# A two-block network on one Trainium2 core: unused columns ahead of the matmul operands of eight stages

## The chip, the cores and the metric

The kernel runs on one core of one Trainium2 chip, as one program in one launch. The metric is device time in microseconds; what is quoted as the time of a kernel is the median of several executions.

## The reference, cut to what matters

Float32 throughout, 512 tokens of 1024 features. The first block is a hybrid of a linear recurrence and a convolution, followed by a product-key expert layer with 16384 experts. The second block has two layers, each with two feed-forward halves around an attention mixer. The parts that the change touches are products of activations with large weight matrices:

```python
def swiglu(h, w_gate, w_up, w_down):
    return (jax.nn.silu(h @ w_gate) * (h @ w_up)) @ w_down
...
for layer in range(DEPTH_2):
    x = x + 0.5 * swiglu(rms_norm_2(x, ffn1_norm[layer]), ffn1_w_gate[layer], ffn1_w_up[layer], ffn1_w_down[layer])
    ...
    x = x + mix
    x = x + 0.5 * swiglu(rms_norm_2(x, ffn2_norm[layer]), ffn2_w_gate[layer], ffn2_w_up[layer], ffn2_w_down[layer])
    if layer == N_A_LAYERS - 1:
        kv = rms_norm_2(x, kv_norm) @ w_kv
```

and, in the expert layer, the activations of all experts and the weighted sum of their output rows (`act = gelu(u @ x)`, `out = (gate * act) @ v`), which the kernel computes densely for 384 of the 512 tokens.

## The kernel before, in words

Features lie on the 128 partitions, tokens along the free dimension. A weight matrix comes as panels of 128 x 1024 float32 through a ring of four slots (`weight_ring`), loaded by the SyncE queue in a fixed order. To keep float32 accuracy with the faster `float32r` products, each panel is split in two: ScalarE copies it to `weight_high` in two halves (`split_high`, lines 250 and 252), and GpSimd subtracts that from the panel to give `weight_low` (`split_low_panel`, line 278). The activations are split in the same way into a high and a low tensor, ahead of their use.

`part_products` (lines 282 to 302) is the product of one panel: for each of its chunks of 128 weights it issues high x high (line 292) and high x low (line 293), and afterwards low x high for all chunks (line 299). With eight chunks that is 24 matmuls. The stationary operand is a 128 x 128 chunk of the weights, and the moving operand is one chunk of the activations: 512 float32r columns in most stages, and 384 in the expert layer (`DENSE_TOKENS`, tokens 128 to 511).

The moving operands are these tensors, each a [128 partitions, chunks, columns] float32r array, allocated as stages open and close and one behind the other:

- `normed_high` / `normed_low`: the input of most products, allocated once at the start of the program
- `parked_high0`, `parked_high1`, `parked_low0`, `parked_low1` in `parked_experts`: gated activations of 12 groups of eight expert panels, written by VectorE (lines 1591 and 1593)
- `expert_high`, `expert_low` in `experts`: the same for the last four groups (lines 1876 and 1878)
- `hidden_high`, `hidden_low` in `swiglu`: what the down projection of each of the four feed-forward halves reads, written by VectorE (lines 2056 and 2058)
- `middle_high` / `middle_low` and `last_high` / `last_low`, made by `other_input`: the input of the second feed-forward half of a layer (and, for `middle`, of the shared keys and values), written by ScalarE and VectorE through `NextInput` (lines 487 and 491)

The pitch from one chunk to the next is 2048 bytes (512 columns) or 1536 bytes (384 columns), both multiples of 512. So every chunk of such a tensor starts at the same residue modulo 512 bytes as the tensor itself. In the built program all of them, and `weight_high` and `weight_low` too, start at residue 128: 16384 bytes stay reserved at the bottom, four small constants of 32 bytes follow, and everything after that has a size that is a multiple of 512.

One more place serves as a comparison: in the first block's convolution, line 699 multiplies a 128 x 128 diagonal matrix with 512 plain float32 columns that slide by one column (4 bytes) a tap. Over its 124 matmuls the moving operand starts at 62 different residues, from 192 to 440 in steps of 4 bytes with one step of 8.

Of the kernel before, what the change touches and what calls it, by code (L numbers as in the profile page):

```python
# [231 lines left out]
def panel(dram, j, width=None, column=0):  # L232

    return dram[bass.ds(j, 1), :, column:column + (width or PANEL)].rearrange("o p n -> p (o n)")
# [70 lines left out]
def n_hi(m, tokens=slice(0, T)):  # L305
    return lambda c: m.n_hi[:, c, tokens]


def n_lo(m, tokens=slice(0, T)):
    return lambda c: m.n_lo[:, c, tokens]  # L310
# [772 lines left out]
def panels_ahead(dram, at=0, widths=(PANEL,) * SLOTS):  # L1083
    return [(panel(dram, at + s, w), w) for s, w in enumerate(widths)]
# [472 lines left out]
def parked_experts(m, io, picked):  # L1557
# [16 lines left out]
    with ExitStack() as ctx:  # L1574
# [2 lines left out]
        value = space.take(E, DENSE)  # L1577
        tmp = space.take(2, DENSE)
        buffers = space.take(SLOTS, DENSE)
        hi = [m.tensor(f"parked_high{h}", E, DENSE, dt=FR, ctx=ctx) for h in range(2)]  # L1580
        lo = [m.tensor(f"parked_low{h}", E, DENSE, dt=FR, ctx=ctx) for h in range(2)]
        by_token = gates.rearrange("p n (j t) -> p n j t", j=E)
# [146 lines left out]
def experts(m, io, picked, ahead):  # L1729
# [13 lines left out]
    with ExitStack() as ctx:  # L1743
        space = Space(m, ctx, "experts", E * DENSE + (SLOTS + 2) * DENSE)
        gates = space.take(DENSE // SPREAD_T, E * SPREAD_T)
        buffers = space.take(SLOTS, DENSE)
        tmp = space.take(2, DENSE)
        hi = m.tensor("expert_high", E, DENSE, dt=FR, ctx=ctx)
        lo = m.tensor("expert_low", E, DENSE, dt=FR, ctx=ctx)
        by_token = gates.rearrange("p n (j t) -> p n j t", j=E)  # L1750
# [198 lines left out]
        order.step(dve, ins)  # L1949


def swiglu(m, gate_w, up_w, down_w, ahead, source, scale=RowScale, then=None, in_place=False):


    nc = m.nc
    run = m.panels
# [8 lines left out]
    scale = scale and scale(m)  # L1965
# [2 lines left out]
    INSIDE = DC if in_place else 0  # L1968
    with ExitStack() as ctx:
        sg = m.square  # L1970
        hi = m.tensor(f"hidden_high{run}", FC - INSIDE, T, dt=FR, ctx=ctx)
        lo = m.tensor(f"hidden_low{run}", FC - INSIDE, T, dt=FR, ctx=ctx)
        at = lambda t, f: t[:, bass.ds(f, 1), :].rearrange("p o t -> p (o t)")
# [1138 lines left out]
def dilated_layer(m, io, shared, memory):  # L3112

    with ExitStack() as ctx:
        space = Space(m, ctx, "dilated", 22688)
        dilated_attention(m, io, shared, memory, space, panels_ahead(io["b_w_out"]))
# [106 lines left out]
def swiglu_ahead(io, which, layer):  # L3223

    return [(panel(io[f"ffn{which}_{('gate', 'up')[s % 2]}"], layer * FC + s // 2), PANEL) for s in range(SLOTS)]
# [19 lines left out]
def next_gain(m, name, layer=0):  # L3245
    return lambda c: m.v(name, layer * DC + c)


def own_input(m):
    return n_hi(m), n_lo(m)  # L3250


def other_input(m, ctx, name):

    hi = m.tensor(f"{name}_high", DC, T, dt=FR, ctx=ctx)
    lo = m.tensor(f"{name}_low", DC, T, dt=FR, ctx=ctx)
    return lambda c: hi[:, c, :], lambda c: lo[:, c, :]


def feed_forward(m, io, which, layer, ahead, **how):  # L3260
    swiglu(m, io[f"ffn{which}_gate"][layer * FC:(layer + 1) * FC], io[f"ffn{which}_up"][layer * FC:(layer + 1) * FC],
           io[f"ffn{which}_down"][layer * DC:(layer + 1) * DC], ahead, **how)


def second_block(m, io):
    feed_forward(m, io, 1, 0, panels_ahead(io["a_w_in"]), source=own_input(m), scale=NormedScale,
                 then=NextInput(m, next_gain(m, "mix2_g"), *own_input(m)))
    with ExitStack() as both:
        with ExitStack() as first:
            memory = Memory(m, first)  # L3270
            with ExitStack() as ctx:
                mlstm_cell(m, io, memory, Space(m, ctx, "mlstm", 27888), panels_ahead(io["a_w_out"]))
        dilated_half(m, io, Memory(m, both))
    with ExitStack() as ctx:
        source = other_input(m, ctx, "last")
        linear_add(m, io["b_w_out"], swiglu_ahead(io, 2, 1), NextInput(m, next_gain(m, "ffn2_g", 1), *source))
        feed_forward(m, io, 2, 1, (), source=source, in_place=True)


def dilated_half(m, io, memory):  # L3280
    with ExitStack() as ctx:
        kept = Space(m, ctx, "shared", DIL_W // P * T + TT * DIL_W)
        with ExitStack() as inner:
            source = other_input(m, inner, "middle")
            linear_add(m, io["a_w_out"], swiglu_ahead(io, 2, 0), NextInput(m, next_gain(m, "ffn2_g"), *source))
            feed_forward(m, io, 2, 0, panels_ahead(io["w_kv"]), source=source, in_place=True,
                         then=NextInput(m, next_gain(m, "kv_g"), *source))
            shared = shared_keys_values(m, io, swiglu_ahead(io, 1, 1), kept, source,
                                        NextInput(m, next_gain(m, "ffn1_g", 1), *own_input(m)))
        feed_forward(m, io, 1, 1, panels_ahead(io["b_w_q"]), source=own_input(m), scale=None,  # L3290
                     then=NextInput(m, next_gain(m, "mix2_g", 1), *own_input(m)))
        dilated_layer(m, io, shared, memory)

# [161 lines left out]
```

## Time and profile before

| | |
|---|---|
| median of 3 executions | 3785.9 us (3785.13 to 3787.29) |
| the profiled execution, its own time | 3782.49 us |
| its span, first to last instruction | 3780.7 us |
| PE (matmul) busy | 3597.0 us, 95% |
| PEld (weight load) busy | 3066.2 us, 81% |
| DVE / ACT / POOL busy | 2138.2 / 1499.7 / 1916.7 us |
| DMA moved | 565.13 MB |

PE is the TensorE's matmuls and PEld its weight loads, which overlap them; DVE is VectorE, ACT ScalarE, POOL GpSimd, SP SyncE. Matmuls are pipelined, so one matmul's record is longer than the time from its start to the next one's start. In a dense stretch the rate is therefore read from the starts: a panel of 24 matmuls from its first start to that of the next panel. The profile's line numbers are those of the kernel before.

### The profile page before, as it was taken

To read this page: it belongs to the slowest core of one execution; us is meant where nothing else is said; L and a number is where in the kernel's file an instruction comes from. 1 tells how busy PE (TensorE), PEld (TensorE's weight loads), DVE (VectorE), ACT (ScalarE), POOL (GpSimd) and SP (SyncE) were. 2 spreads that over 40 slices of the span, in tenths; PEclk is the share of its full clock that TensorE was granted. 3 is DMA by queue.
4 is the path that set the end of the run, shared out by engine and by line. 5 is a ranking of instruction groups with operands and counts; after the bars stand their busy time and mean duration, and the time that the engine had idled before them with its cause. 6 is when DMAs were issued, how large, how long until landed. Compare 5 with 4: busy or idle time off the path is not lost. (4 is left out here: it accounts for less than half of the span.)

```text
span 3780.7 us, 50559 instructions
## 1 busy us (share of the span) xinstructions
PE 3597.0 (95%) x17260; PEld 3066.2 (81%) x17260; DVE 2138.2 (57%) x3425; ACT 1499.7 (40%) x2624; POOL 1916.7 (51%) x1466
## 2 busy tenths in 40 slices
PE   7988999899999989999999998999999999899999
PEld 5746899898999989998887765788778887567887
DVE  4875599885799977665333536433343332554330
ACT  2342455674333324354332444443234432444432
POOL 0453477345777867755544432454445544024454
PEclk9999999999999999999999998999999999799999
DMA  4202345466999979942233211223222233012233
GB/s 181 73 17 84 102 163 169 157 222 247 376 385 381 402 295 341 345 173 96 95 94 104 84 56 39 92 97 94 89 86 98 94 94 128 12 37 92 97 93 93
DMA packets 170409, 565.13 MB, mean 149 GB/s; under 512 B 15122, under 2 KB 55186, under 8 KB 152757
## 3 DMA queue, kind: packets, MB, share of 16 engines
q1 hardware_dynamic: 151860, 429.52, 33.8%
q0 software_dynamic: 18432, 134.23, 8.9%
q8 instruction: 54, 0.88, 0.1%
q14 instruction: 63, 0.51, 0.0%
HBM read 516.23 MB, written 47.45 MB: 149 GB/s over the span
## 5 line engine op out<-in xcount | busy, mean ns | idle before, releaser
L278 POOL TENSOR_TENSOR weight_low<-weight_ring,weight_high 128x512 fp32r<-128x512 f32 x1264 | 1726.0, 1387 | 1720.9 <-ACT weight_high L250 1396.5
L292 PE MATMUL banks<-normed_high,weight_high 128*128 128x512 f32 (+1 forms) x2528 | 952.9, 377 | 29.2 <-DVE normed_low L882 8.6
L293 PE MATMUL banks<-normed_low,weight_high 128*128 128x512 f32 (+1 forms) x2528 | 942.0, 373 | 0.0
L250 ACT ACTIVATE weight_high<-weight_ring 128x512 fp32r<-128x512 f32 x632 | 398.6, 631 | 1308.7 <-PE banks L299 1252.2
L299 PE MATMUL banks<-normed_high,weight_low 128*128 128x512 f32 (+1 forms) x2528 | 573.7, 368 | 5.6 <-POOL weight_low L278 5.3
L292 PEld LDWEIGHTS banks<-normed_high,weight_high 128*128 128x128 f32 x2528 | 485.4, 192 | 99.6 <-issue 26.0
L293 PEld LDWEIGHTS banks<-normed_low,weight_high 128*128 128x128 f32 x2528 | 485.1, 192 | 62.0 <-issue 2.6
L299 PEld LDWEIGHTS banks<-normed_high,weight_low 128*128 128x128 f32 x2528 | 462.9, 188 | 67.8 <-POOL weight_low L278 8.8
L252 ACT ACTIVATE weight_high<-weight_ring 128x512 fp32r<-128x512 f32 (+1 forms) x632 | 389.6, 617 | 90.2 <-PE banks L299 79.8
L2051 DVE TENSOR_TENSOR square<-square,banks 128x512 f32<-128x512 f32 x88 | 60.4, 687 | 410.0 <-PE banks L299 408.4
L292 PE MATMUL banks<-parked_high,weight_high 128*128 128x384 f32 x768 | 260.3, 339 | 20.1 <-DVE parked_low L1593 13.7
L293 PE MATMUL banks<-parked_low,weight_high 128*128 128x384 f32 x768 | 259.0, 337 | 0.0
L2073 DVE SCALAR_TENSOR_TENSOR residual<-banks,residual 128x512 f32<-128x512 f32 x32 | 22.1, 691 | 362.9 <-PE banks L299 362.9
L292 PE MATMUL banks<-hidden_high,weight_high 128*128 128x512 f32 x576 | 224.1, 389 | 0.0
L293 PE MATMUL banks<-hidden_low,weight_high 128*128 128x512 f32 x576 | 224.1, 389 | 0.0
L1535 DVE SCALAR_TENSOR_TENSOR picked_rows<-picked_rows,banks 128x1024 f32<-128x1024 f32 x128 | 155.6, 1216 | 58.5 <-DMA picked_rows<-in_expert_rows,picked_experts 58.4
L292 PE MATMUL banks<-middle_high,weight_high 128*128 128x512 f32 x448 | 179.6, 401 | 0.0
L293 PE MATMUL banks<-middle_low,weight_high 128*128 128x512 f32 x448 | 176.3, 394 | 0.0
L1541 DVE SCALAR_TENSOR_TENSOR banks<-picked_rows,picked_weight,banks 128x1024 f32<-128x1024 f32 x128 | 164.1, 1282 | 1.5 <-ACT picked_weight L1553 1.5
L292 PEld LDWEIGHTS banks<-parked_high,weight_high 128*128 128x128 f32 x768 | 146.3, 190 | 22.7 <-DVE parked_low L1593 14.7
L1524 POOL DMA_INDIRECT picked_rows<-in_expert_rows,picked_experts x128 | 132.7, 1036 | 45.3 <-DVE banks L1541 28.5
L299 PE MATMUL banks<-parked_high,weight_low 128*128 128x384 f32 x768 | 152.2, 340 | 0.0
(373 smaller groups left out, 5624.2 us busy)
## 6 DMA issues: line engine op xcount, KB each, us to landing
weight_ring<-in_experts SPq DMA_DIRECT2D x256, 512.0 KB, 6.8
weight_ring<-in_ffn_gate SPq DMA_DIRECT2D x88, 512.0 KB, 3.7
weight_ring<-in_ffn_up SPq DMA_DIRECT2D x88, 512.0 KB, 3.7
weight_ring<-in_ffn_down SPq DMA_DIRECT2D x64, 512.0 KB, 3.5
expert_gates<-spread_space SPq DMA_DIRECT2D x6, 4096.0 KB, 13.2
parked_space<-expert_gates SPq DMA_DIRECT2D x24, 768.0 KB, 10.0
parked_space<-parked_activations SPq DMA_DIRECT2D x20, 768.0 KB, 12.4
weight_ring<-in_a_w_in SPq DMA_DIRECT2D x28, 512.0 KB, 3.7
```

Source lines behind the costliest of these rows:

```text
L250: m.nc.scalar.activation(m.w_hi[:, s % PARTS, 0:HALF], m.ring[:, s, 0:HALF], ACT.Copy).then_inc(m.half_high, 1)
L252: m.nc.scalar.activation(m.w_hi[:, s % PARTS, HALF:width], m.ring[:, s, HALF:width], ACT.Copy).then_inc(m.high, 1)
L278: m.nc.gpsimd.tensor_tensor(m.w_lo[:, s % PARTS, at], m.ring[:, s, at], m.w_hi[:, s % PARTS, at].bitcast(FP), ALU.subtract).then_inc(done, 1)
L292: m.nc.tensor.matmul(out, w_hi, hi(c), start=(first and c == 0), stop=False)
L293: m.nc.tensor.matmul(out, w_hi, lo(c), start=False, stop=False)
L299: ins = m.nc.tensor.matmul(out, w_lo, hi(c), start=False, stop=(last and c == chunks - 1))
L1524: m.nc.gpsimd.indirect_dma_start(picked.rows[:, k % ROWS, :], None, io["expert_rows"], bass.IndirectOffsetOnAxis(ap=picked.expert[:, k:k + ...
L1535: m.nc.vector.scalar_tensor_tensor(out=halves[:, 0], in0=halves[:, 0], scalar=1.0, in1=picked.token, op0=ALU.mult, op1=ALU.mult, accum_out ...
L1541: m.nc.vector.scalar_tensor_tensor(out=picked.total, in0=halves[:, 1], scalar=picked.weight[:, k:k + 1], in1=picked.total, op0=ALU.mult, o ...
L2051: nc.vector.tensor_tensor(tile, tile, m.bank[2 * v + 1][:, :], ALU.mult).then_inc(product.sem, 1)
L2073: ins = nc.vector.scalar_tensor_tensor(out=x, in0=m.bank[c % 4][:, :], scalar=0.5, in1=x, op0=ALU.mult, op1=ALU.add)
```

## The change

A tensor of a few float32 columns that nothing reads or writes is allocated directly ahead of each of these operand tensors, in the same scope. It moves the operands, and whatever is allocated behind them in that scope, up by its size. The sizes are 48 columns for `parked`, 24 for `expert`, 104, 24, 40 and 24 for the four feed-forward halves in the order of the program, 120 for `middle` and 112 for `last`.

```diff
         buffers = space.take(SLOTS, DENSE)
+        m.tensor("parked_gap", 48, ctx=ctx)
         hi = [m.tensor(f"parked_high{h}", E, DENSE, dt=FR, ctx=ctx) for h in range(2)]
...
         tmp = space.take(2, DENSE)
+        m.tensor("expert_gap", 24, ctx=ctx)
         hi = m.tensor("expert_high", E, DENSE, dt=FR, ctx=ctx)
...
-def swiglu(m, gate_w, up_w, down_w, ahead, source, scale=RowScale, then=None, in_place=False):
+def swiglu(m, gate_w, up_w, down_w, ahead, source, scale=RowScale, then=None, in_place=False, gap=1):
...
         sg = m.square
+        m.tensor(f"hidden_gap{run}", gap, ctx=ctx)
         hi = m.tensor(f"hidden_high{run}", FC - INSIDE, T, dt=FR, ctx=ctx)
...
-def other_input(m, ctx, name):
-
+def other_input(m, ctx, name, gap):
+
+    m.tensor(f"{name}_gap", gap, ctx=ctx)
     hi = m.tensor(f"{name}_high", DC, T, dt=FR, ctx=ctx)
...
-    feed_forward(m, io, 1, 0, panels_ahead(io["a_w_in"]), source=own_input(m), scale=NormedScale,
+    feed_forward(m, io, 1, 0, panels_ahead(io["a_w_in"]), source=own_input(m), scale=NormedScale, gap=104,
...
-        source = other_input(m, ctx, "last")
+        source = other_input(m, ctx, "last", 112)
...
-        feed_forward(m, io, 2, 1, (), source=source, in_place=True)
+        feed_forward(m, io, 2, 1, (), source=source, in_place=True, gap=24)
...
-            source = other_input(m, inner, "middle")
+            source = other_input(m, inner, "middle", 120)
...
-            feed_forward(m, io, 2, 0, panels_ahead(io["w_kv"]), source=source, in_place=True,
+            feed_forward(m, io, 2, 0, panels_ahead(io["w_kv"]), source=source, in_place=True, gap=24,
...
-        feed_forward(m, io, 1, 1, panels_ahead(io["b_w_q"]), source=own_input(m), scale=None,
+        feed_forward(m, io, 1, 1, panels_ahead(io["b_w_q"]), source=own_input(m), scale=None, gap=40,
```

The sequence of instructions on each of the five engines is the same before and after; only addresses differ. In the built program the operands start at these residues modulo 512 bytes:

| operand | matmuls that read it | before | after |
|---|---|---|---|
| parked | 2304 of 384 columns | 128 | 320 |
| expert | 768 of 384 columns | 128 | 224 |
| hidden, first feed-forward half of layer 0 | 528 of 512 columns | 128 | 32 |
| middle | 1344 of 512 columns | 128 | 96 |
| hidden, second half of layer 0 | 336 of 512 columns | 128 | 192 |
| hidden, first half of layer 1 | 528 of 512 columns | 128 | 288 |
| last | 1056 of 512 columns | 128 | 64 |
| hidden, second half of layer 1 | 336 of 512 columns | 128 | 160 |
| normed (not shifted) | the rest | 128 | 128 |

The weight tensors stay at 128. Behind `middle`, the scratch region of the shared keys and values (`kv_space`) moves to residue 96; behind `expert`, two small tensors move to 224. No transfer to or from memory reads or writes a shifted tensor.

## Rows read from the trace of the kernel before

**Rows 1.** The profile's first part: span, and busy time of the engines.
```profile
span 3780.7 us, 50559 instructions
PE 3597.0 (95%) x17260; PEld 3066.2 (81%) x17260; DVE 2138.2 (57%) x3425; ACT 1499.7 (40%) x2624; POOL 1916.7 (51%) x1466
```

**Rows 2.** The critical chain, its shares of the span by line.
```profile
by line: PE banks L293 3.2%; PE banks L299 3.2%; PE banks L292 3.2%; PE banks L457 0.0%; DVE residual L2073 0.0%; issue 0.0%
```

**Rows 3.** Busy us (xinstructions) by stretch: parked, expert, normed, hidden, middle, last, hidden.
```profile
core 0: us, PE busy (x) PEld busy (x) DVE busy (x) ACT busy (x) POOL busy (x), PEclk, DMA share, GB/s
966.20:1395.70 429.50, 409.35 (x2305) 406.62 (x2304) 391.76 (x561) 152.06 (x339) 329.62 (x265) 0.98 0.98 373
1438.70:1691.70 253.00, 240.72 (x1362) 238.27 (x1360) 175.34 (x246) 106.73 (x237) 181.76 (x148) 0.98 0.79 294
1699.10:1940.40 241.30, 241.30 (x1058) 199.22 (x1057) 103.12 (x118) 98.96 (x135) 121.87 (x88) 0.99 0.30 97
1940.50:2060.20 119.70, 119.70 (x529) 98.92 (x527) 33.74 (x31) 32.05 (x54) 57.64 (x46) 1.00 0.32 94
2374.20:2615.70 241.50, 241.50 (x1059) 199.60 (x1058) 91.22 (x107) 99.71 (x135) 123.03 (x91) 0.99 0.30 97
3417.90:3657.80 239.90, 239.90 (x1059) 198.54 (x1058) 91.49 (x107) 99.69 (x135) 123.47 (x91) 1.00 0.30 98
3663.10:3777.60 114.50, 114.44 (x505) 94.44 (x504) 4.86 (x8) 24.65 (x44) 51.52 (x44) 1.00 0.31 93
```

**Rows 4.** Groups by line and shape on PE: the shifted operands at line 292.
```profile
L292 PE MATMUL banks<-parked_high,weight_high 128*128 128x384 f32 x768 | 260.3, 339 | 20.1 <-DVE parked_low L1593 13.7 <-ACT weight_high L250 6.4
L292 PE MATMUL banks<-hidden_high,weight_high 128*128 128x512 f32 x576 | 224.1, 389 | 0.0
L292 PE MATMUL banks<-middle_high,weight_high 128*128 128x512 f32 x448 | 179.6, 401 | 0.0
L292 PE MATMUL banks<-last_high,weight_high 128*128 128x512 f32 x352 | 137.3, 390 | 0.0
L292 PE MATMUL banks<-expert_high,weight_high 128*128 128x384 f32 x256 | 86.1, 336 | 4.5 <-DVE expert_low L1878 4.5
```

**Rows 5.** Timeline of PE, a panel of 512 columns (start us, us of the piece).
```profile
1804.47 0.39 PE L292 MATMUL banks<-normed_high,weight_high 128*128 128x512 f32 x1
...
1808.10 1.98 PE L299 MATMUL banks<-normed_high,weight_low 128*128 128x512 f32 x8
1809.91 0.39 PE L292 MATMUL banks<-normed_high,weight_high 128*128 128x512 f32 x1
```

**Rows 6.** Timeline of PE, a panel of 384 columns in the parked stage.
```profile
1153.57 0.33 PE L292 MATMUL banks<-parked_high,weight_high 128*128 128x384 f32 x1
...
1157.73 0.33 PE L292 MATMUL banks<-parked_high,weight_high 128*128 128x384 f32 x1
```

**Rows 7.** Busy us of three short stretches: float32 convolution, panel of 512, panel of 384.
```profile
192.20:206.50 14.30, 14.30 (x35) 6.37 (x34) 9.51 (x14) 13.98 (x22) 12.60 (x16) 1.00 0.00 1
1804.47:1809.91 5.44, 5.44 (x25) 4.51 (x24) 0.69 (x1) 3.18 (x4) 2.54 (x2) 1.00 0.31 110
1153.57:1157.73 4.16, 4.16 (x26) 4.16 (x25) 4.13 (x4) 0.83 (x2) 3.79 (x4) 1.00 1.03 394
```

**Rows 8.** Convolution taps, line 699: a timeline piece, and durations (min/median/max) of all 124.
```profile
192.19 14.33 PE L699 MATMUL banks<-hybrid_space 128*128 128x512 f32 x33
L699 PE MATMUL banks<-hybrid_space x124: 590/592/594, 192.2 to 249.3; 128*128 128x512 f32 x124
```

**Rows 9.** Groups on ACT and DVE: the same operation with operands at two residues.
```profile
L487 ACT ACTIVATE normed_high<-residual,vectors 128x512 fp32r<-128x512 f32 x32 | 22.9, 718 | 19.9 <-DVE residual L2073 8.3 <-DVE residual L1020 7.3 <-PE banks L568 4.3
L809 ACT ACTIVATE normed_high<-hybrid_space,vectors 128x512 fp32r<-128x512 f32 x4 | 2.9, 715 | 12.6 <-DVEq L994 12.6
L3104 DVE SCALAR_TENSOR_TENSOR shared_space<-shared_space,vectors,kv_space 128x512 f32<-128x512 f32 x6 | 4.5, 752 | 0.2
L998 DVE SCALAR_TENSOR_TENSOR normed_low<-hybrid_space,vectors,normed_high 128x512 fp32r<-128x512 f32 x4 | 2.9, 750 | 0.5 <-DVE hybrid_space L993 0.5
```

## The prediction

> **What bounds the kernel now.** I read the busy times first: PE is busy for 95% of the span and no other engine for more than 57% (PEld, which overlaps PE, for 81%) [rows 1]. The chain that ended last names only PE's three product lines with shares worth a figure, 3.2% each [rows 2]. It is followed only through the kernel's last part, so the stages have to be read one by one. The busy times by stretch show three kinds of stage [rows 3]. In the feed-forward stretches PE is busy the whole time while DVE, ACT and POOL are at half or less. In the parked stretch PE (409.35 of 429.5 us), DVE (391.76) and the DMA (share 0.98) are all nearly full. The expert stretch lies between them.
>
> So what counts is the rate at which PE takes matmuls, and whether that rate can depend on an operand's address. A panel of 512 columns takes 1809.91 - 1804.47 = 5.44 us for 24 matmuls, 226.7 ns each [rows 5]. A panel of 384 columns takes 1157.73 - 1153.57 = 4.16 us, 173.3 ns each [rows 6]. The granted clock is 1.00 in both panels, the 2.4 GHz level [rows 7], at which one column a cycle would be 213.3 and 160.0 ns. So each float32r matmul pays 13.3 ns beyond its columns, 32 cycles, whatever its width.
>
> **What the change does, part by part.** It adds no instruction, removes none and moves none: every engine's sequence is as before, no transfer touches a shifted tensor, and no wait is new. What differs is the start residue of the moving operands of 2304 + 768 + 528 + 1344 + 336 + 528 + 1056 + 336 = 7200 matmuls, from 128 to eight other values. These are three matmuls for each high x high one in the groups: (768 + 256 + 576 + 448 + 352) x 3 = 7200 [rows 4].
>
> *The unused tensors themselves.* Nothing reads or writes them: 0 us.
>
> *PE reading its moving operand.* The trace has no float32r matmul at another residue than 128, so the effect must be bounded by the nearest rows. Plain float32 on line 699 takes 62 residues from 192 to 440, and its records last 590 to 594 ns over all 124 [rows 8]. From a timeline piece of 33, (14.33 - 0.592) / 32 = 429.3 ns from start to start [rows 8], at granted clock 1.00 [rows 7]. That is two times 512 columns (426.7 ns) plus 2.6 ns, and the records vary by 4 ns over the residues. A float32 matmul takes twice the cycles for the same bytes, so it is not the same case, but it is the only row with other residues. Scaled to one pass, the 4 ns become at most 2 ns a matmul.
>
> The second row that bears on this is about interference. In the 384-column panel PE, PEld, DVE (4.13 of 4.16 us), POOL (3.79) and the DMA (1.03) are all active at once; in the 512-column panel DVE is active for 0.69 of 5.44 us and the DMA share is 0.31 [rows 7]. The excess is 13.3 ns in both. If other engines' or the DMA's accesses collided with PE's reads in some address-dependent way, the crowded panel should pay more. It does not.
>
> I take 0 ns a matmul, because the nearest row (another residue, the same engine and the same number of bytes) shows none. The bounds for one matmul are 12.0 ns less (the excess falls to what the float32 row pays in one pass: 226.7 - 429.3 / 2) and the growth with the residue that the second rival prices.
>
> *DVE and ACT writing and reading the shifted tensors.* The same scaled copy on ACT takes 718 ns with its input at 128 and 715 at 192; the same DVE operation takes 752 ns with all operands at 128 and 750 with one at 192 [rows 9]. So 0 again, with a bound of 3 ns an operation either way. In the feed-forward stretches that lies under PE. In the parked stretch it would not be fully hidden, DVE being busy for 391.76 of 429.5 us, but 3 ns on two operations for each of 96 chunks is 0.6 us.
>
> **Sum.** 7200 x 0 + 0 = 0. The profiled execution's own 3782.49 us (span 3780.7 plus 1.8 around it) stays 3782.5. That execution lies 3.4 us under the median of the runs shown, 3785.9. A timed median should therefore be 3785.9 + 0, or 3786. About 0.2%, 7.6 us, is what a measurement of this kernel can tell from no change.
>
> **Rival one, faster: the excess of 13.3 ns is a conflict between the weight load and the moving operand, because both now start at residue 128.** For it: every float32r matmul in the trace has both at 128 and pays, while line 699, with different residues, pays only 2.6 ns on two passes [rows 8]. Against it: a conflict should vary with how the two streams run past each other, and the excess is 32 cycles at both widths. The price: the 4128 matmuls of the feed-forward stages (528 + 336 + 528 + 336 + 1344 + 1056) gain 12.0 ns each, 49.5 us, since their panels are PE's alone. The expert stage's 768 gain up to 9.2 us. In the parked stage the DMA (0.98) and DVE leave nothing to gain. That gives 3785.9 - 58.7 = 3727, or 3699 if all 7200 gained. It decides as soon as even 2 ns a matmul are regained on the 4128.
>
> The Trainium skill, page "TensorE: Matmul & The Clock Gate", section "Wait — 56ns, not 53.3ns?", gives 215.7 ns from start to start for 512 columns at the full clock; the trace's 226.7 disagrees. If the shifted operands came to that figure, my estimate from the page is 4128 x 11.0 = 45.4 us less in the feed-forward stages. The Trainium skill, page "SBUF — State Buffer", section "Who interferes with whom", gives PE two independent read ports and says that it waits on nobody, which speaks against this rival; no run here has shown it yet.
>
> **Rival two, slower: a float32r operand is read from the 512-byte boundary below it, so a matmul pays a quarter of the residue in columns.** For it: 128 bytes are 32 float32 columns, exactly the 32 cycles of excess at both widths [rows 5, 6]. Against it: line 699 at residues 192 to 440 would then pay 48 to 110 columns at least once, 20 to 46 ns, where 2.6 ns are seen [rows 8]. The price by stage, with (new residue - 128) / 4 cycles at 2.4 GHz: parked 2304 x 20.0 ns = 46.1 us, expert 768 x 10.0 = 7.7, hidden -5.3, +2.2, +8.8 and +1.1, middle 1344 x -3.3 = -4.5, last 1056 x -6.7 = -7.0. The sum is +49.1 us, 3835. It would be paid in full, since a slower PE only frees the other engines. Any dependence that grows with the residue in the parked stage decides it: 3.3 ns on those 2304 are 7.6 us.
>
> **Rival three: the change doesn't do what it says**, because the allocator places the operands where they were. The built program has them at the new residues, so I give it nothing; its time would be the same 3786.
>
> **How the numbers follow.** No dependence on the residue has 0.82: two rows, one with other residues and one with all engines active, say so. Rival one has 0.08 and rival two 0.07; their main support is one coincidence each. The last 0.03 are for small effects that I have not named, 0.01 faster and 0.02 slower. That makes 0.09 faster, 0.82 same and 0.09 slower. The forecast is 3786. The range is that of the likeliest case alone, which already holds the 8 in 10: from 3779 (the profiled execution's 3782.5 with the same 3.4 us once more) to 3793, as far above. The rivals' 3727 and 3835 lie outside.
>
> **What would show it.** In the new profile a panel of parked operands still takes 4.16 us and panels of hidden, middle and last operands still 5.44. The parked stretch stays at 429.5 us within its waits, and the stretch that reads only the unshifted `normed` operands [rows 3] stays at 241.3. If a shifted 512-column panel comes down towards 5.15 us (24 x 214.7), rival one holds. If parked panels take 4.64 us (24 x 193.3) and `last` panels 5.28, rival two does. The prediction is wrong if any one of the eight stages has a start-to-start time that differs from 226.7 or 173.3 by more than 2 ns.

## The result, and the profile after

The changed kernel takes 3807.97 us (median of 4 executions, 3804.0 to 3815.41) against 3786.6 us of the kernel before measured beside it (4 executions, 3785.13 to 3794.57). The ratio is 1.0057 with an interval of 1.0038 to 1.0075: slower by about 21 us. The forecast was no change, 3786, and its range ended at 3793.

The profiled execution of the changed kernel took 3804.0 us, with a span of 3802.2 us against 3780.7 before [rows 1], so 21.5 us more. The first part of its profile holds the span and the busy time of the engines:

```profile
span 3802.2 us, 50559 instructions
PE 3630.0 (95%) x17260; PEld 3068.4 (81%) x17260; DVE 2130.9 (56%) x3425; ACT 1501.1 (39%) x2624; POOL 1919.0 (50%) x1466
```

The counts are the same as before on every engine, and DVE, ACT, POOL and PEld are each within 8 us of [rows 1]. Only PE is busy for longer, by 33.0 us. The next view of the same kernel gives the busy times of the stretches of [rows 3], in the same order (parked, expert, normed, hidden, middle, last, hidden), each from its first matmul to the start of its last:

```profile
core 0: us, PE busy (x) PEld busy (x) DVE busy (x) ACT busy (x) POOL busy (x), PEclk, DMA share, GB/s
966.00:1391.10 425.10, 409.40 (x2304) 406.51 (x2304) 389.30 (x562) 153.06 (x340) 330.49 (x265) 0.99 0.99 377
1431.20:1684.50 253.30, 243.19 (x1361) 240.72 (x1360) 174.66 (x247) 106.69 (x237) 182.25 (x149) 0.98 0.79 293
1691.80:1933.10 241.30, 240.88 (x1058) 198.69 (x1057) 103.16 (x118) 98.82 (x135) 121.92 (x88) 1.00 0.30 97
1933.30:2057.00 123.70, 123.70 (x529) 99.26 (x527) 33.70 (x31) 32.23 (x54) 57.73 (x46) 1.00 0.31 91
2372.20:2620.60 248.40, 248.40 (x1059) 199.75 (x1058) 90.74 (x107) 99.66 (x135) 123.09 (x91) 0.99 0.30 95
3429.90:3676.80 246.90, 246.90 (x1059) 198.76 (x1058) 91.06 (x107) 99.80 (x135) 123.64 (x91) 1.00 0.30 95
3682.20:3799.00 116.80, 116.80 (x505) 94.33 (x503) 4.84 (x7) 24.67 (x44) 51.49 (x44) 1.00 0.30 91
```

Take the first number behind each stretch (its length) and compare it with [rows 3]. The normed stretch, whose operand was not shifted, has its 241.30 us again. Each shifted stretch of 512 columns is longer: hidden by 4.0 us (123.70 against 119.70), middle by 6.9, last by 7.0, the last hidden one by 2.3. The granted clock is 0.99 or 1.00 in all of them, the 2.4 GHz level, as before, so the clock is not what changed. PE is busy without a gap in them, so no new wait stands there either: the matmuls themselves come at a slower rate. The parked stretch, where the second rival put most of its cost, is 4.4 us *shorter* (425.10 against 429.50), and the expert one 0.3 us longer.

The rate is read as in [rows 5]. A timeline of PE in the changed kernel shows a panel of `middle` (24 matmuls between its first row and its last), then the boundary of two `last` panels, then a panel of the unshifted `normed` (start us, us of the piece):

```profile
2402.13 0.40 PE L292 MATMUL banks<-middle_high,weight_high 128*128 128x512 f32 x1
...
2405.86 2.03 PE L299 MATMUL banks<-middle_high,weight_low 128*128 128x512 f32 x8
2407.73 0.40 PE L292 MATMUL banks<-middle_high,weight_high 128*128 128x512 f32 x1
...
3450.88 2.03 PE L299 MATMUL banks<-last_high,weight_low 128*128 128x512 f32 x8
...
3456.48 2.03 PE L299 MATMUL banks<-last_high,weight_low 128*128 128x512 f32 x8
...
1802.74 0.39 PE L292 MATMUL banks<-normed_high,weight_high 128*128 128x512 f32 x1
...
1806.37 0.39 PE L299 MATMUL banks<-normed_high,weight_low 128*128 128x512 f32 x1
```

A `middle` panel takes 2407.73 - 2402.13 = 5.60 us, 233.3 ns a matmul, where 5.44 us and 226.7 ns stood before. A `last` panel takes 5.60 us too (3456.48 - 3450.88). The unshifted `normed` operand keeps its rate: (1806.37 - 1802.74) / 16 = 226.9 ns. Each panel of 24 matmuls is timed from its first start to the next panel's; the medians over the panels of a stage give the table:

```
operand                residue before, after   ns a matmul before, after
parked (384 columns)        128, 320              173.3, 176.7
expert (384 columns)        128, 224              173.3, 176.7
hidden, layer 0 first       128,  32              226.7, 234.3
middle                      128,  96              226.7, 233.3
hidden, layer 0 second      128, 192              226.7, 229.6
hidden, layer 1 first       128, 288              226.7, 234.2
last                        128,  64              226.7, 233.3
hidden, layer 1 second      128, 160              226.7, 233.5
normed (not shifted)        128, 128              226.7, 226.7
```

Not one of the eight kept its rate, none became faster, and the excess neither grows nor falls with the residue: 64, 96 and 288 cost about the same. Summed over the feed-forward stages, before against after, this is 4.0 (hidden, layer 0 first half) + 6.9 (middle) + 1.2 (the rest of `middle`, the shared keys and values) + 1.2 (hidden, layer 0 second half) + 4.0 (hidden, layer 1 first half) + 7.0 (last) + 2.3 (hidden, layer 1 second half) = 26.6 us. The span grew by 21.5 us only. The parked stretch is 4.4 us shorter, the piece from its end to the start of the expert stretch takes 40.1 us instead of 43.0, and the other pieces differ by 1.3 us at most. The experiments below show that the parked stretch varies by as much without the change.

### The profile page after: what moved, and what is told of

Same layout as the page of the kernel before. It is cut to its first block and busy times, and to the rows that moved or that the text cites. A ratio compares the mean times of both kernels' runs of the same rounds, so it can differ in the third digit from the quotient of the medians.

```text
span 3802.2 us, 50559 instructions
## 1 busy us (share of the span) xinstructions
PE 3630.0 (95%) x17260; PEld 3068.4 (81%) x17260; DVE 2130.9 (56%) x3425; ACT 1501.1 (39%) x2624; POOL 1919.0 (50%) x1466
## 5 line engine op out<-in xcount | busy, mean ns | idle before, releaser
L292 PE MATMUL banks<-normed_high,weight_high 128*128 128x512 f32 (+1 forms) x2528 | 949.8, 376 | 26.2 <-DVE normed_low L882 8.9
L293 PE MATMUL banks<-normed_low,weight_high 128*128 128x512 f32 (+1 forms) x2528 | 939.9, 372 | 0.0
L292 PEld LDWEIGHTS banks<-normed_high,weight_high 128*128 128x128 f32 x2528 | 483.8, 191 | 96.6 <-issue 24.1
L293 PEld LDWEIGHTS banks<-normed_low,weight_high 128*128 128x128 f32 x2528 | 483.5, 191 | 61.9 <-issue 2.3
L292 PE MATMUL banks<-parked_high,weight_high 128*128 128x384 f32 x768 | 260.4, 339 | 15.8 <-DVE parked_low L1594 10.3
L293 PE MATMUL banks<-parked_low,weight_high 128*128 128x384 f32 x768 | 259.3, 338 | 0.0
L293 PE MATMUL banks<-hidden_low,weight_high 128*128 128x512 f32 x576 | 227.8, 396 | 0.0
L292 PE MATMUL banks<-hidden_high,weight_high 128*128 128x512 f32 x576 | 227.6, 395 | 0.0
L292 PE MATMUL banks<-middle_high,weight_high 128*128 128x512 f32 x448 | 182.4, 407 | 0.0
L293 PE MATMUL banks<-middle_low,weight_high 128*128 128x512 f32 x448 | 178.3, 398 | 0.0
L1541 DVE SCALAR_TENSOR_TENSOR banks<-picked_rows,picked_weight,banks 128x1024 f32<-128x1024 f32 x128 | 164.1, 1282 | 0.7 <-ACT picked_weight L1553 0.7
L292 PEld LDWEIGHTS banks<-parked_high,weight_high 128*128 128x128 f32 x768 | 144.9, 189 | 18.9 <-DVE parked_low L1594 11.3
## 6 DMA issues: line engine op xcount, KB each, us to landing
expert_gates<-spread_space SPq DMA_DIRECT2D x6, 4096.0 KB, 13.3
```

The source lines that it names most:

```text
L292: m.nc.tensor.matmul(out, w_hi, hi(c), start=(first and c == 0), stop=False)
L293: m.nc.tensor.matmul(out, w_hi, lo(c), start=False, stop=False)
L1541: m.nc.vector.scalar_tensor_tensor(out=picked.total, in0=halves[:, 1], scalar=picked.weight[:, k:k + 1], in1=picked.total, op0=ALU.mult, o ...
```

## The experiments

So PE pays for the address. Three theories say how. **A**: what counts is the distance between the moving operand and the weights, both of which lay at residue 128 before. **B**: what counts is the residue of the moving operand by itself, and 128 happens to be a good one. **C**: the shifted operand collides with the accesses of another engine or of the DMA in these stages. Three kernels with gaps in other places, and a kernel of matmuls alone, separate them. In the diffs below a line with + or - is against the kernel before, unless the text says otherwise.

**Everything at residue 32.** The kernel before, with one unused tensor ahead of all others, so that weights and moving operands move together:

```diff
         self.nc, self.ctx = nc, ctx
+        self.tensor("first_gap", 104)
         self.x = self.tensor("residual", DC, T)
```

> The kernel before with one unused tensor of 104 columns ahead of everything, so that moving operands, weights and all other tensors stand at residue 32 together. Theory A (what counts is the distance between the start of the moving operand and the start of the weights): the distance is 0 as before, so panels stay at 5.44 and 4.16 us and the time at that of before, 3787 us within 0.2%. Theory B (what counts is the moving operand's own residue, 128 being a good one): every float32r matmul is at 32, where the changed kernel's hidden operands took 234 ns, so 8832 matmuls of 512 columns pay 7 ns more: 62 us slower, about 3849, and more if those of 384 columns pay too. Theory C (a shifted tensor collides with the other engines' tensors that stayed at 128): everything has moved together, so as A.

Measured: a median of 3790.46 us against 3787.64 of the kernel before on the same chip, ratio 1.0002 (0.9975 to 1.0028). The timeline of PE in this kernel, a `normed` panel from the start of one of its matmuls to that of the same matmul in the next panel (the added line moves L292 to L293):

```profile
1808.38 0.39 PE L293 MATMUL banks<-normed_high,weight_high 128*128 128x512 f32 x1
...
1813.82 0.39 PE L293 MATMUL banks<-normed_high,weight_high 128*128 128x512 f32 x1
```

That is 5.44 us, as in [rows 5], at residue 32, where `hidden` cost 234.3 ns a matmul in the changed kernel. B falls, and with it the second rival in every form that looks at the moving operand alone.

**The weights alone at 224.** The moving operands stay at 128; two gaps move only `weight_high` and `weight_low`:

```diff
         self.ring = self.tensor("weight_ring", SLOTS, PANEL)
+        self.tensor("weight_gap", 24)
         self.w_hi = self.tensor("weight_high", PARTS, PANEL, dt=FR)
         self.w_lo = self.tensor("weight_low", PARTS, PANEL, dt=FR)
+        self.tensor("after_weight_gap", 104)
```

> The kernel before with only the two weight tensors moved, to residue 224; all moving operands stay at 128. The distance moving minus weights is -96, the same as that of the hidden operands at 32 in the changed kernel. Theory A: all 512-column matmuls at about 234 ns, 8832 x 7 = 62 us slower, about 3849, a little more with the 384-column ones. Theory B: the moving operands are where they were, so no change, 3787 within 0.2%. Theory C (collisions of the moving operands with other engines' tensors): no change either, since those have not moved against each other except the weights.

Measured: 3842.65 us, ratio 1.0139 (1.0092 to 1.0187), 53 us more by the ratio; the 62 us expected lie inside its interval, 35 to 71 us. The timeline of PE in this kernel, again a `normed` panel (two added lines, so L292 is L294 here):

```profile
1801.41 0.39 PE L294 MATMUL banks<-normed_high,weight_high 128*128 128x512 f32 x1
...
1805.16 2.04 PE L301 MATMUL banks<-normed_high,weight_low 128*128 128x512 f32 x8
1807.04 0.39 PE L294 MATMUL banks<-normed_high,weight_high 128*128 128x512 f32 x1
```

The busy time of its whole normed stretch, by engine as above:

```profile
1710.00:1958.80 248.80, 248.80 (x1058) 199.53 (x1057) 102.63 (x118) 99.06 (x135) 121.93 (x88) 1.00 0.29 94
```

The panel takes 5.63 us, 234.6 ns a matmul, and the stretch 248.80 us against 241.30 in [rows 3], although no moving operand was shifted. Theory A holds: shifting either side costs the same. The 384-column matmuls of this kernel kept their 173.3 ns, which A did not expect; the widths come up again below.

**Gaps of 512 bytes.** The changed kernel with every gap at 128 columns, so that the tensors are there and the residues are not changed:

```diff
-        m.tensor("parked_gap", 48, ctx=ctx)
+        m.tensor("parked_gap", 128, ctx=ctx)
...
-    feed_forward(m, io, 1, 0, panels_ahead(io["a_w_in"]), source=own_input(m), scale=NormedScale, gap=104,
+    feed_forward(m, io, 1, 0, panels_ahead(io["a_w_in"]), source=own_input(m), scale=NormedScale, gap=128,
```

(against the changed kernel; the other six gaps likewise)

> The changed kernel with every unused tensor at 128 columns, so that all operands are at other addresses than before but again at residue 128. Theories A, B and C all give the time of before, 3787 within 0.2%, and 226.7 and 173.3 ns a matmul. If it is as slow as the changed kernel, residues modulo 512 are not what counts, and the shift itself or the address beyond 512 bytes is.

Measured: 3781.9 us against 3787.64, ratio 0.9988 (0.9966 to 1.001), with 226.7 and 173.3 ns in every stage. The unused memory itself costs nothing.

**A table of distances.** A kernel of its own leaves the network out and returns its input. It holds 16 copies of a moving operand and 16 of the weights, 32 bytes apart modulo 512, and issues 16 float32r matmuls of 512 columns for each of the 256 pairs, with no other engine at work:

```python
for w in weights:
    for n, m in enumerate(moving):
        for k in range(REPEAT):
            at = k % 4 * P
            ins = nc.tensor.matmul(banks[:, n % 8, :], w[:, at:at + P], m[:, :], start=(k == 0), stop=(k == REPEAT - 1))
```

> A kernel of its own that leaves the network out and returns its input: groups of 16 float32r matmuls of 512 columns, each with its own weight load, for 16 start residues of the moving operand times 16 of the weights, in steps of 32 bytes, with no other engine at work. Theory A: 226.7 ns where the two residues are equal, in every row of the table the same series shifted, about 234 ns at distances of -96, -64 and -32 and 229.5 at +64. Theory B: the same series in every row, with 226.7 where the moving operand is at 128. Theory C: 226.7 everywhere, as no other engine works.

The timeline of PE in this kernel shows one row for a pair; the number behind "at" is the residue in bytes of the moving operand and of the weights:

```profile
57.34 3.79 PE L58 MATMUL banks<-moving_at256b,weights_at000b 128*128 128x512 f32 x16
60.97 3.90 PE L58 MATMUL banks<-moving_at288b,weights_at000b 128*128 128x512 f32 x16
64.71 3.83 PE L58 MATMUL banks<-moving_at320b,weights_at000b 128*128 128x512 f32 x16
68.38 3.89 PE L58 MATMUL banks<-moving_at352b,weights_at000b 128*128 128x512 f32 x16
...
469.52 3.79 PE L58 MATMUL banks<-moving_at224b,weights_at224b 128*128 128x512 f32 x16
473.15 3.90 PE L58 MATMUL banks<-moving_at256b,weights_at224b 128*128 128x512 f32 x16
476.89 3.83 PE L58 MATMUL banks<-moving_at288b,weights_at224b 128*128 128x512 f32 x16
480.56 3.89 PE L58 MATMUL banks<-moving_at320b,weights_at224b 128*128 128x512 f32 x16
```

Take the difference of two starts and divide by 16. With the weights at 0, moving operands at 256, 288 and 320 give 226.9, 233.8 and 229.4 ns. With the weights at 224, the same three figures (226.9, 233.8, 229.4) stand at 224, 256 and 288. So what counts is moving minus weights, and 256 bytes apart is as good as 0. The spacing inside each group of 16, as the median of the 32 groups that have the same distance modulo 256:

```
distance, bytes     0     32     64     96    128    160    192    224
ns a matmul       227.1  233.5  229.7  233.2  232.9  234.3  232.8  232.8
```

C falls as well: the cost is there with every other engine idle. The table also prices the change. The distances of the eight operands from weights at 128 give hidden 528 x 7.2 ns, 336 x 2.6, 528 x 7.2 and 336 x 6.4, middle 1344 x 5.7 and last 1056 x 5.7: 3.8 + 0.9 + 3.8 + 2.1 + 7.7 + 6.0 = 24.3 us, where the stages showed 26.6.

**Which stages pay in the end.** The changed kernel in two halves: once with the 384-column gaps of `parked` and `expert` back at 128 columns, once with those two as changed and the other six at 128 columns.

```diff
-        m.tensor("parked_gap", 48, ctx=ctx)
+        m.tensor("parked_gap", 128, ctx=ctx)
...
-        m.tensor("expert_gap", 24, ctx=ctx)
+        m.tensor("expert_gap", 128, ctx=ctx)
```

(the first half, against the changed kernel; the second half has the other six at 128 instead)

> The changed kernel with the gaps of parked and expert at 128 columns (residue 128 again), the other six as changed. From the table's distances: hidden at 32 and 288, 528 matmuls each at 7.2 ns more, 7.6 us; middle 1344 x 5.7 = 7.7; last 1056 x 5.7 = 6.0; the two hidden of 336 0.9 and 2.1: 24 us together, all of it on PE's path. If the loss of the changed kernel is the feed-forward stages' alone, this run is 24 us (0.64%) slower than before, as slow as the changed kernel within its interval; if the expert stages carry a part of it, it is less.

> The changed kernel with only the gaps of parked and expert as changed, all others at 128 columns. PE's start-to-start time in these stages was 176.3 ns in the changed kernel, 3 ns more than before, on 3072 matmuls: 9 us (0.24%) if PE sets the pace there; nothing if the DMA or VectorE does.

Measured: the six feed-forward gaps alone take 3815.56 us against 3785.09 on that chip, ratio 1.0067 (1.0042 to 1.0092), some 25 us. The gaps of `parked` and `expert` alone take 3784.67 us, ratio 0.9997 (0.9981 to 1.0012), no difference. In the second kernel's profile expert panels take 176.7 ns a matmul and parked ones 174.7 (medians). Its parked stretch, busy time by engine:

```profile
964.40:1390.50 426.10, 412.23 (x2306) 410.52 (x2304) 389.60 (x561) 153.25 (x340) 327.91 (x265) 0.98 0.98 375
```

PE is busy for 412.23 us here, 2.9 more than the 409.35 of [rows 3], and the stretch is none the longer for it: the DMA share is 0.98 and DVE is busy for 389.60 us, so these bound it too. Its length was between 424.9 and 436.9 us in the profiled executions of this study, up and down without regard to its matmuls' spacing: both ends stand at an unchanged 173.3 ns, 424.9 us with the six feed-forward gaps alone and 436.9 us with the weights at 224. So the 4.4 us by which it was shorter in the changed kernel are within its own spread, and no gain of the change.

**Sizes, types and finer steps.** A second kernel of matmuls alone (the network is left out again) keeps the weights at 0 and varies the moving operand by 4 bytes, the columns, the number of weight columns and the number format. It was to tell whether the extra time is the weight load's (then fewer weight columns should shrink it) or a fixed step of each matmul:

```python
groups(lambda n, k, m: nc.tensor.matmul(banks[:, n, :], w(k), m[:, 1:T + 1], **flags[k]))
...
groups(lambda n, k, m: nc.tensor.matmul(banks[:, n, 0:384], w(k), m[:, 0:384], **flags[k]))
...
groups(lambda n, k, m: nc.tensor.matmul(banks[0:32, n, :], w(k)[:, 0:32], m[:, 0:T], **flags[k]))
groups(lambda n, k, m: nc.tensor.matmul(banks[:, n, :], w(k).bitcast(FP), m[:, 0:T].bitcast(FP), **flags[k]))
```

> A kernel of its own that leaves the network out and returns its input. Weights at residue 0; moving operands at distances 0 to 224 bytes in steps of 32, and on further source lines in steps of 4 bytes; then 384 and 256 columns, then weights of 64 and of 32 columns, then plain float32, then float16. Theory A1 (the weight load's reads and the moving operand's reads get in each other's way, so the excess is paid for each weight column): with 64 weight columns the excess of 33 cycles at distance 0 and of 47 to 50 at the others halves, with 32 it quarters; plain float32 shows none, as in the trace of before; float16 reads half the bytes and pays half or less. Theory A2 (the excess of 32 cycles is a fixed cost of a float32r matmul and only what comes on top is a conflict): with 64 and 32 weight columns 32 cycles stay at distance 0 and only the 6 to 17 on top shrink. Both: some pattern within 32 bytes that the table in steps of 32 could not show, either the same as at the neighbours or in steps of 16 bytes.

The timeline of PE in this kernel, a few of its groups of 16 matmuls: line 68 is 4 bytes beyond the distance in the name, line 77 has 256 moving columns, line 78 has 64 weight columns, line 80 is plain float32, line 83 float16:

```profile
60.70 4.00 PE L68 MATMUL banks<-moving_at096b,weights_at000b 128*128 128x512 f32 x16
64.54 3.99 PE L68 MATMUL banks<-moving_at128b,weights_at000b 128*128 128x512 f32 x16
...
302.95 2.08 PE L77 MATMUL banks<-moving_at000b,weights_at000b 128*128 128x256 f32 x16
304.87 2.05 PE L77 MATMUL banks<-moving_at032b,weights_at000b 128*128 128x256 f32 x16
...
314.33 1.99 PE L77 MATMUL banks<-moving_at192b,weights_at000b 128*128 128x256 f32 x16
316.16 2.05 PE L77 MATMUL banks<-moving_at224b,weights_at000b 128*128 128x256 f32 x16
...
318.05 3.85 PE L78 MATMUL banks<-moving_at000b,weights_at000b 128*64 128x512 f32 x16
321.73 3.87 PE L78 MATMUL banks<-moving_at032b,weights_at000b 128*64 128x512 f32 x16
...
377.35 13.89 PE L80 MATMUL banks<-moving_at000b,weights_at000b 128*128 128x512 f32 x32
391.08 13.90 PE L80 MATMUL banks<-moving_at032b,weights_at000b 128*128 128x512 f32 x32
404.81 13.90 PE L80 MATMUL banks<-moving_at064b,weights_at000b 128*128 128x512 f32 x32
...
487.21 3.62 PE L83 MATMUL banks<-half_at000b,half_weights_at000b 128*128 128x512 f16 x16
490.67 3.62 PE L83 MATMUL banks<-half_at032b,half_weights_at000b 128*128 128x512 f16 x16
494.12 3.62 PE L83 MATMUL banks<-half_at064b,half_weights_at000b 128*128 128x512 f16 x16
```

- Plain float32 takes 13.73 / 32 = 429.1 ns at all eight distances, and float16 3.46 / 16 = 216 ns at all of them. Of the three formats only float32r is sensitive to the distance. The 16 float32 matmuls of a group stand as 32 records, two for each.
- With 4 bytes more than a multiple of 32, float32r takes 234.4 to 239.9 ns (3.84 / 16 = 240.0 by the first two rows); with 12, 16 or 28 bytes more it came down to 226.7 to 227.0 at some distances. No group or panel at 512 columns averaged below 226.6, so the kernel before stood at the best rate that these runs found.
- With 64 weight columns the time is 229.9 to 232.9 ns, with 32 it is 230.4 to 235.9, and at distance 0 both (230.2 and 231.7) are above the 227.1 of 128 columns. So the extra time is not in proportion to the weights that are loaded.
- With 384 moving columns the spacing is 173.2 to 176.4 ns over distances in steps of 32 bytes: 173.2 to 173.5 at 0, 32 and 64, 176.4 at 96, and 174.1 at the 160 at which the kernel with weights at 224 kept its 173.3. With 16 bytes more it reached 179.1. In steps of 32 bytes a 384-column matmul thus pays some 3 ns at most where a 512-column one pays 7.
- With 256 moving columns it is the other way round. Distance 0 is the dearest, 1.92 / 16 = 120.0 ns, and 192 the cheapest, 1.83 / 16 = 114.4 (106.7 ns would be one column a cycle). So the 13.3 ns of distance 0 are not a fixed step of every matmul, and "equal residues are best" is shown for 512 columns under 128 weight columns and not for every shape.

**Whose weight load is it?** A third kernel of matmuls alone (network left out) mixes weights at distance 0 ("near") and 96 bytes off ("far") in pairs and fours under one moving operand, to see whether a matmul pays for its own weights or for those of the next, which are loaded while it runs:

```python
...
run([(near, m0), (near, m0), (far, m0), (far, m0)] * 32)
run([(near, m0), (near, m0), (near, m0), (near, m0), (far, m0), (far, m0), (far, m0), (far, m0)] * 16)
ins = run([(near, m0), (near, m0), (near, moving[5]), (near, moving[5])] * 32)
```

The last of these sequences has one set of weights under moving operands at 0 and 160 in turn.

> A kernel of its own that leaves the network out and returns its input: float32r matmuls of 512 columns with the moving operand at residue 0. First 64 with weights at 0 (distance 0, table 226.7 to 227.1 ns), then 64 with weights at 96 (table 234 ns), then pairs and fours of the two in turn, then pairs of moving operands at 0 and 160 with weights at 0. Each spacing runs from one start to the next. Theory own: a matmul pays for the distance to its own weights; in the pairs both matmuls with near weights then take 227 and both with far ones 234. Theory next: the matmul pays while the weights of the one behind it are loaded; then the second of each pair takes the value of the other kind, so a pair of near ones and a pair of far ones each have one of 227 and one of 234. If the conflict theory is wrong altogether, the spacings follow neither.

Steady runs gave 226.7 ns (near, once the clock is at its upper level) and 234.3 ns (far). The timeline of PE in the fours:

```profile
90.63 1.07 PE L60 MATMUL banks<-moving_at000b,weights_at000b 128*128 128x512 f32 x4
91.54 1.09 PE L60 MATMUL banks<-moving_at000b,weights_at096b 128*128 128x512 f32 x4
92.47 1.07 PE L60 MATMUL banks<-moving_at000b,weights_at000b 128*128 128x512 f32 x4
```

Four near ones take 0.91 us and four far ones 0.93, close to the steady rates. One by one the near matmuls took 226.2 to 228.0 ns and the far ones 231.0, 232.0, 237.0 and 232.0. In pairs, though, the near ones took 232.5 and 232.0 and the far ones 229.0 and 226.4, which neither reading expects. In the last sequence all four positions took 232.0 to 234.2 ns, so the near pair paid as much as the far one; neither reading expects that either.

The changed kernel shows that a matmul's time also hangs on what ran before it. In the second feed-forward half of layer 0, panels of `hidden` (at 192) alternate with panels of `normed`, which was not shifted. Such a `normed` panel behind a `hidden` one:

```profile
2634.92 0.85 PE L299 MATMUL banks<-hidden_high,weight_low 128*128 128x512 f32 x3
2635.61 0.40 PE L292 MATMUL banks<-normed_high,weight_high 128*128 128x512 f32 x1
...
2637.92 0.39 PE L292 MATMUL banks<-normed_high,weight_high 128*128 128x512 f32 x1
...
2639.28 1.52 PE L299 MATMUL banks<-normed_high,weight_low 128*128 128x512 f32 x6
```

Its first ten matmuls take 2637.92 - 2635.61 = 2.31 us, 231 ns each; the next six take 1.36 us, 226.7 ns each. The cost of the shifted operand outlasts it by some ten matmuls. Pairs that change every second matmul never come to rest by that measure, so they can't tell which load a matmul pays for, and that is left open.

**Gaps of 256 bytes.** The changed kernel with all gaps at 64 columns. Operands now lie at residue 384, and the two `hidden` behind `middle` and `last` at 128, so every distance from the weights is 0 modulo 256:

```diff
-    source = other_input(m, inner, "middle", 120)
+    source = other_input(m, inner, "middle", 64)
```

(against the changed kernel; the other seven gaps likewise)

> The changed kernel with every unused tensor at 64 columns, 256 bytes, so that parked, expert, middle, last and two of the hidden operands are at residue 384, 256 away from the weights' 128, and the two hidden operands behind middle and last are at 128 again. From the table, where distances of 0 and 256 both took 227 ns: panels of 5.44 and 4.16 us as before, and the time of before within 0.2%. If 512 and not 256 bytes is the period inside the network too, the six shifted stages lose as they did in the changed kernel, 20 us or more.

Measured: 3785.96 us against 3788.74 on that chip, ratio 0.9999 (0.9974 to 1.0023). The timeline of PE, a `middle` panel:

```profile
2401.85 0.39 PE L292 MATMUL banks<-middle_high,weight_high 128*128 128x512 f32 x1
...
2407.29 0.39 PE L292 MATMUL banks<-middle_high,weight_high 128*128 128x512 f32 x1
```

Back to 5.44 us. Inside the network too, the period is 256 bytes: these operands are shifted and cost nothing.

## Why the prediction was wrong

- **What bounds the kernel** was read rightly: PE alone in the feed-forward stages, PE together with DVE and the DMA in the parked one. Both halves of that reading were borne out, since 6.6 ns a matmul went straight into the time of `middle` and `last`, while 1.4 ns (parked) and 3.4 ns (expert) a matmul made no difference in the run that shifted these two alone.
- **The unused tensors at 0 us**: right, by the gaps of 512 and of 256 bytes.
- **DVE and ACT at 0** [rows 9]: right. The operations that write the shifted tensors have the same medians in both profiles within 2 ns (`last_high` on ACT 725 before and 723.5 after, `hidden_high` on DVE 1283 and 1282, `parked_low` on DVE 559 and 559).
- **"PE reading its moving operand", 0 ns a matmul: this is the step that failed.** The value was taken from the plain float32 taps of line 699 as the nearest row with another residue, "the same engine and the same number of bytes" [rows 8]. The measured price in the stages is 2.9 to 7.6 ns for a 512-column matmul, 26.6 us in sum, and 3.4 ns for a 384-column one. All eight stages passed the 2 ns that the prediction had set as its own sign of being wrong. Plain float32 takes 429.1 ns at every distance, so that row would have read flat whatever float32r does. A record of it takes 429 ns where float32r takes 227, and each matmul stands as two records, so the 124 of [rows 8] are 62 matmuls at 62 residues, and the 429.3 ns that the prediction took for a whole float32 matmul are half of one. The prediction did write that it "is not the same case", and then let it decide.
- **The second support**, that the crowded panel of 384 columns pays no more than the quiet one of 512 [rows 7], is true and answers another question. It speaks against interference from other engines, which the table of distances excluded. The two operands whose distance counts are both PE's own, and both were at the same residue in every float32r row of the trace, so no row of before could show it.
- **The first rival** had the right pair, weights and moving operand, and the wrong sign for this kernel. At 512 columns the same residue is among the best places and not the cause of the 13.3 ns: no group or panel there averaged below 226.6 ns. Only with 256 columns, which no shifted stage has, was it the dearest. Its bound of 12.0 ns less came again from the float32 row, and there was no bound on the other side for the same mechanism. The Trainium skill, page "SBUF — State Buffer", section "Who interferes with whom", gives PE two independent read ports and has it wait on nobody. For float32r these runs disagree with the independence: with the weights alone moved by 96 bytes, the normed stretch went from 241.30 to 248.80 us at the same clock.
- **The second rival** would have had parked panels at 4.64 us and `last` panels at 5.28. They take 4.24 (median over the panels) and 5.60, and a whole kernel at residue 32 runs as before.
- **The sum** missed by what the feed-forward stages lost: 26.6 us by the stretches, 21.5 in the span, 21 in the medians. The range was too narrow for the same reason as the sum: it was the likeliest case alone, resting at 0.82 on a row of another number format.

What stays open is the inside of PE: why the cost of a distance is uneven (64 bytes cheap, 32 dear), why it is smaller at 384 columns and turned round at 256, why float32r pays 13.3 ns beyond its 512 columns even at the best distance, why the cost outlasts the shifted operand, and whether the running matmul or the next weight load is held up. The runs exclude other engines, the residue of one operand by itself and a price per weight column; they show no mechanism.

## What to carry to other kernels

Where PE is the bound and the products are float32r with 512 moving and 128 weight columns, place the moving operands and the weights so that their addresses agree modulo 256 bytes. It costs at most a gap of 252 bytes, and a tensor of odd size in front of either cost this kernel 0.6 to 1.4%. At other widths measure first: with 256 columns the equal residues were the worst of eight. When a row is to stand in for a case that the trace doesn't show, ask first whether that row could have shown the effect at all: another number format at another rate could not. And when every row of a trace has two things equal, the price of making them unequal must be bounded on both sides.

## What the runs showed of the hardware that was not expected

- A float32r matmul of 512 columns under 128 weight columns takes 226.6 to 239.9 ns from start to start at granted clock 1.00, by the distance between the moving operand and the weights: 227.1 ns at 0 modulo 256 bytes, 229.7 at 64, 232.8 to 234.3 at the other multiples of 32, up to 239.9 with 4 bytes more.
- float16 takes 216 ns and plain float32 429.1 ns for each of the two records of a matmul, at all eight distances tried. The Trainium skill, page "TensorE: Matmul & The Clock Gate", section "Wait — 56ns, not 53.3ns?", gives 215.7 ns for 512 columns; the float16 rows agree, and float32r stays at least 10.9 ns above it.
- With 384 columns the effect is some 3 ns at distances in steps of 32 bytes (173.2 to 176.4 ns). With 256 columns distance 0 is the dearest (120.0 ns, against 114.4 at 192). With 64 or 32 weight columns the effect does not go away.
- The cost outlasts the shifted operand: behind a shifted panel the first ten matmuls of an unshifted one took 231 ns each, and the next six 226.7.
